# Constant TensorE products in waits, a first layer loaded in parts, and three changes of order, in a kernel of ten sublayers

### What is the reference?

```python
def rmsnorm(x, g):
    xf = x.astype(jnp.float32)
    y = xf * lax.rsqrt(jnp.mean(xf * xf, axis=-1, keepdims=True) + EPS)
    return (y * g.astype(jnp.float32)).astype(x.dtype)

def pool_delta_mixer(h, w_in, pool_w, pool_scale, conv_w, a_log, dt_bias, o_norm, w_out):
    z = h @ w_in
    u, q, k, v, gate, beta_l, alpha_l = split_cols(z, A_SIZES)      # 512 each, then 4 and 4
    y_pool = multiscale_pool(u, pool_w, pool_scale)
    y_dn = gated_deltanet(q, k, v, gate, beta_l, alpha_l, conv_w, a_log, dt_bias, o_norm)
    return jnp.concatenate([y_pool, y_dn], axis=-1) @ w_out

def _conv_ffn(h, w_up, conv_w, conv_b, w_down):
    gate, val = jnp.split(h @ w_up, 2, axis=-1)
    return (jax.nn.silu(_dwconv3(gate, conv_w, conv_b)) * val) @ w_down
```

### What was edited?

A helper issues plain float32 matmuls of constants, 256 columns each, into a bank that the next real product overwrites. It is called at the head of the by-rows product (7), around the sums of a norm (5 before them, 6 or 12 after), in the final norm (14), before the memory keys (6), in the squared-relu product (7 and 3) and around the sparse queries (3 and 3). In the first layer the first loads are cut into parts and put in another order, the convolved tiles come before the pooled ones, each step of the loop makes weight tile n + 5 before it takes the values of tile n (before: tile n + 1, from tile 4 on), and the eight-column product holds `wba` still and moves h, followed by a copy and four transposes. In the feed-forward the silu of a tile is issued one tile later. In the squared-relu product the fifth weight tile is made before the norm's row factor.

```diff
+    def keep_running(self, pe, bank, times):
+        for _ in range(times):
+            pe.matmul(self.bank(bank, 256), self.c("ident"), self.const[:, 0:256], start=True, stop=True)
...
             if norm:
-                norm.sums(pe)
+                norm.sums(pe, BANKS - 1)
...
             pe.wait_ge(*drained.at(0))
+            k.keep_running(pe, 0, 7)
...
-    def sums(self, pe):
+    def sums(self, pe, free_bank=None):
+        if free_bank is not None and self.begun < len(self.jobs):
+            self.k.keep_running(pe, free_bank, 5)
         for j in range(self.begun, len(self.jobs)):
             self.sum_of(pe, j)
+        if free_bank is not None:
+            self.k.keep_running(pe, free_bank, 6 if len(self.jobs) > 1 else 12)
...
                 self.sums(pe)
+                self.k.keep_running(pe, 7, 14)
...
-            act.wait_ge(*tables.at(32))
+            nc.scalar.preload_act_table_set(LN_AND_EXP)
+            act.wait_ge(*gain_landed.at(16))
             for t in range(KT):
-                if t % 4 == 0:
-                    act.wait_ge(*x_landed[t // 4].at(16))
+                if t % 2 == 0:
+                    act.wait_ge(*x_landed[t // 2].at(16))
                 act.activation(parts["operand_rounded"][:, t, :], k.x[:, t, 0:SEQ], ACT.Copy, scale=gain[:, t:t + 1]).then_inc(x_rounded.sem, 1)
-            round_weights(0)
+                if t == 1:
+                    round_weights(0)
...
             for n in range(tiles):
-                if 4 <= n < tiles - 1:
-                    round_weights(n + 1)
-                if n >= 5:
-                    silu(n - 5)
-            silu(11)
+                if n + 5 < tiles:
+                    round_weights(n + 5)
+                if 1 <= n <= 12:
+                    silu(n - 1)
...
             for n in range(tiles):
-                if 4 <= n < tiles - 1:
-                    cut(n + 1)
+                if n + 5 < tiles:
+                    cut(n + 5)
                 take(n)
-                if n < 4:
-
-                    for t in (2 * n, 2 * n + 1):
+                if n >= 12:
+
+                    for t in (2 * (n - 12), 2 * (n - 12) + 1):
                         dve.scalar_tensor_tensor(out=norm.like_rows(0, k.h[:, t, 0:SEQ]), in0=norm.like_rows(0, k.x[:, t, 0:SEQ]),
                                                  scalar=gain[:, t:t + 1], in1=rows[:, 2], op0=ALU.mult, op1=ALU.mult)
...
-            for t in range(TT):
-                for kt in range(KT):
-                    mm = nc.tensor.matmul(k.bank(0)[:, t * 8:t * 8 + 8], k.h[:, kt, t * P:(t + 1) * P], wba[:, kt, :],
-                                          start=(kt == 0), stop=(kt == KT - 1))
+            for kt in range(KT):
+                mm = nc.tensor.matmul(k.bank(1, SEQ, heads), wba[:, kt, :], k.h[:, kt, 0:SEQ], start=(kt == 0), stop=(kt == KT - 1))
             mm.then_inc(made.sem, 1)
             pe.wait_ge(*gate_landed)
             gate_tile(0)
+            pe.wait_ge(*ba_copied.at(1))
+            for t in range(TT):
+                mm = nc.tensor.transpose(k.bank(0)[:, t * 8:t * 8 + 8], ba_rows[:, t * P:(t + 1) * P], k.c("ident")[heads, 0:8])
+            mm.then_inc(made.sem, 1)
...
+            k.keep_running(pe, 0, 6)
             keys(0)
...
+                    if first and pos in (0, mt):
+                        k.keep_running(pe, pos, 3 if pos else 7)
...
             for m in range(1, 4):
                 cut(0, 0, m)
+            cut(0, 1, 0)
             norm.refine(dve, 0)
...
     def silu(act, chunk, m, g, bank, before):
-        if m < 2:
-            act.wait_ge(*drained.at(before + 1))
-            out = hidden_tile(chunk, m, g)
+        if 0 < m < 3:
+            act.wait_ge(*drained.at(before - G + 1))
+            out = hidden_tile(chunk, m - 1, g)
             act.activation(out, out, ACT.Silu).then_inc(gated.sem, 1)
...
-                for dst, src in ((k.vec[:, :], dram["vectors"]), (k.const[:, :], dram["consts"])):
+                sp.dma_start(k.vec[:, 0:KT], dram["vectors"][:, 0:KT]).then_inc(k.counter("first_gain_landed").sem, 16)
+                two_of_x(0)
+                sp.dma_start(ring[:, :, 0:P], chunk[:, :, 0:P]).then_inc(k.counter("first_tile_landed").sem, 16)
+                for i in range(1, 4):
+                    two_of_x(i)
+                sp.dma_start(ring[:, :, P:4 * P], chunk[:, :, P:4 * P]).then_inc(k.counter("weights_landed_0").sem, 16)
+                first["ahead"] = 1
+                for dst, src in ((k.vec[:, KT:], dram["vectors"][:, KT:]), (k.const[:, :], dram["consts"])):
                     sp.dma_start(dst, src).then_inc(k.counter("operands_landed").sem, 16)
```

More of the change, by code:

```diff
@@ L1243, in pool_delta_inputs @@
     w_rounded, w_cut = k.counter("weight_tile_rounded"), k.counter("weight_tile_cut")
-    tables, x_landed = k.counter("operands_landed"), [k.counter(f"x_landed_{i}") for i in range(2)]
+    tables, x_landed = k.counter("operands_landed"), [k.counter(f"x_landed_{i}") for i in range(4)]
+    gain_landed, tile_landed = k.counter("first_gain_landed"), k.counter("first_tile_landed")
     count = [0]
@@ L1270, in _ @@
         def _(pe):
-            pe.wait_ge(*tables.at(32))
             for n in range(tiles):
-                if n % mt == 0:
-                    pe.wait_ge(*landed[n // mt % 2].at(16 * (n // (2 * mt)) + 16))
                 pe.wait_ge(*w_cut.at(n + 1))
@@ L1289, in _ @@
                 if n == 3:
+                    pe.wait_ge(*tables.at(32))
                     norm.sum_of(pe, 0)
@@ L1298, in round_weights @@
             def round_weights(n):
-                if n % mt == 0:
+                if n == 0:
+                    act.wait_ge(*tile_landed.at(16))
+                elif n == 1 or n % mt == 0:
                     act.wait_ge(*landed[n // mt % 2].at(16 * (n // (2 * mt)) + 16))
@@ L1308, in silu @@
                 act.activation(QKV[:, j, :], QKV[:, j, :], ACT.Silu)
-            act.wait_ge(*tables.at(32))
+            nc.scalar.preload_act_table_set(LN_AND_EXP)
+            act.wait_ge(*gain_landed.at(16))
             for t in range(KT):
-                if t % 4 == 0:
-                    act.wait_ge(*x_landed[t // 4].at(16))
+                if t % 2 == 0:
+                    act.wait_ge(*x_landed[t // 2].at(16))
                 act.activation(parts["operand_rounded"][:, t, :], k.x[:, t, 0:SEQ], ACT.Copy, scale=gain[:, t:t + 1]).then_inc(x_rounded.sem, 1)
-            round_weights(0)
+                if t == 1:
+                    round_weights(0)
             round_weights(1)
-            nc.scalar.preload_act_table_set(LN_AND_EXP)
             for t in range(KT):
@@ L1343, in take @@
                 dve.wait_ge(*made.at(n + 1))
-                dst = U[:, n, :] if n < 4 else fresh
+                dst = U[:, n - 12, :] if n >= 12 else fresh
                 op = dve.tensor_tensor(norm.like_rows(0, dst), norm.like_rows(0, k.bank(n % BANKS)), rows[:, 2], ALU.mult)
                 op.then_inc(taken.sem, 1)
-                if n < 4:
+                if n >= 12:
                     return
                 dve.wait_ge(*taken.at(n + 1))
-                j = n - 4
+                j = n
                 taps = [k.v("conv_w", tap * 12 + j, 1) for tap in range(DN_CONV)]
@@ L1353, in take @@
                 dve.sem_inc(convolved.sem, 1)
-            dve.wait_ge(*tables.at(32))
+            dve.wait_ge(*gain_landed.at(16))
             for t in range(KT):
@@ L1360, in _ @@
                                          op1=ALU.subtract).then_inc(x_cut.sem, 1)
-            for n in range(5):
+                if t == 1:
+                    cut(0)
+            for n in range(1, 5):
                 cut(n)
@@ L1364, in _ @@
             dve.wait_ge(*norm.v_step.at(2))
+            dve.wait_ge(*tables.at(32))
             for n in range(tiles):
-                if 4 <= n < tiles - 1:
-                    cut(n + 1)
+                if n + 5 < tiles:
+                    cut(n + 5)
                 take(n)
-                if n < 4:
-                    for t in (2 * n, 2 * n + 1):
+                if n >= 12:
+                    for t in (2 * (n - 12), 2 * (n - 12) + 1):
                         dve.scalar_tensor_tensor(out=norm.like_rows(0, k.h[:, t, 0:SEQ]), in0=norm.like_rows(0, k.x[:, t, 0:SEQ]),
@@ L1378, in pool_delta_inputs @@
     tables.base += 32
+    gain_landed.base += 16
+    tile_landed.base += 16
+    for i in range(4):
+        x_landed[i].base += 16
     for i in range(2):
-        x_landed[i].base += 16
         landed[i].base += 32
@@ L1403, in delta_prep @@
     strip, heads = k.c("strip"), slice(0, 8)
+    ba_rows, ba_copied = k.region(16640, 512)[heads, :], k.counter("delta_columns_copied")
     made, a_step, v_step = k.counter("gates_product"), k.counter("delta_act"), k.counter("delta_dve")
@@ L1546, in _ @@
             act.wait_ge(*made.at(1))
+            nc.scalar.activation(ba_rows, k.bank(1, SEQ, heads), ACT.Copy).then_inc(ba_copied.sem, 1)
```

(23 more changed lines are left out.)

### What does the profiler show before the change?

How to read it: one execution, slowest core, us unless ns; L and a number is a source line. 1 busy time by engine, 2 the same in 40 slices (tenths; PEclk the granted TensorE clock), 3 DMA queues, 4 the chain that set the end, 5 groups by cost and what they waited for, 6 DMA issues and landing times. The chain is left out here.

```text
span 3820.9 us, 45110 instructions
## 1 busy us (share of the span) xinstructions
PE 3603.6 (94%) x18074; PEld 2783.9 (73%) x18074; DVE 1661.2 (43%) x2742; ACT 1263.7 (33%) x2193; POOL 175.8 (5%) x250
## 2 busy tenths in 40 slices
PE   7999999999999999999989999899999988989999
PEld 5577887878565778777858646688888746767777
DVE  5454543333204655433345524444443435644443
ACT  3223433232014653423241212422122435642222
POOL 1041101000100001100000000000000011000000
PEclk9899999999989999999999989999999989989999
DMA  3276321222210013122211201111122300012222
GB/s 146 89 286 232 119 81 67 88 110 88 103 44 23 1 59 130 45 88 110 110 73 45 76 0 49 40 66 66 66 70 95 125 22 23 1 45 82 89 85 85
DMA packets 30054, 307.76 MB, mean 81 GB/s; under 512 B 3843, under 2 KB 5604, under 8 KB 9157
## 3 DMA queue, kind: packets, MB, share of 16 engines
q1 hardware_dynamic: 29894, 305.52, 21.5%
HBM read 303.41 MB, written 2.10 MB: 80 GB/s over the span
## 5 line engine op out<-in xcount | busy, mean ns | idle before, releaser
L599 PE MATMUL psum<-operand_rounded,weights_rest 128*128 128x512 f32 (+1 forms) x1360 | 517.6, 381 | 28.8 <-DVE weights_rest L556 28.7
L600 PE MATMUL psum<-operand_rounded,weights_rounded 128*128 128x512 f32 (+1 forms) x1360 | 516.6, 380 | 0.0
L601 PE MATMUL psum<-operand_rest,weights_rounded 128*128 128x512 f32 (+1 forms) x1360 | 515.8, 379 | 0.0
L327 PE MATMUL psum<-operand_rounded,weights_rest 128*128 128x512 f32 (+1 forms) x1056 | 384.6, 364 | 30.0 <-DVE weights_rest L346 15.8
L328 PE MATMUL psum<-operand_rounded,weights_rounded 128*128 128x512 f32 (+1 forms) x1056 | 380.4, 360 | 0.0
L565 DVE TENSOR_TENSOR weights_rest<-ring,weights_rounded 128x1024 fp32r<-128x1024 f32 x160 | 195.9, 1224 | 420.1 <-ACT operand_rounded L536 420.0
L535 ACT ACTIVATE weights_rounded<-ring 128x1024 fp32r<-128x1024 f32 x160 | 169.1, 1057 | 449.7 <-PE psum L601 426.4
L599 PEld LDWEIGHTS psum<-operand_rounded,weights_rest 128*128 128x128 f32 x1360 | 259.7, 191 | 79.2 <-issue 31.6
L601 PEld LDWEIGHTS psum<-operand_rest,weights_rounded 128*128 128x128 f32 x1360 | 259.7, 191 | 47.6
L600 PEld LDWEIGHTS psum<-operand_rounded,weights_rounded 128*128 128x128 f32 x1360 | 259.6, 191 | 47.2
L327 PEld LDWEIGHTS psum<-operand_rounded,weights_rest 128*128 128x128 f32 x1056 | 201.9, 191 | 72.8 <-issue 35.8
(11 more groups left out here) (448 smaller groups left out, 6387.6 us busy)
## 6 DMA issues: line engine op xcount, KB each, us to landing
ring<-in_ff_w SPq DMA_DIRECT2D x32, 2048.0 KB, 7.4
ring<-in_w_mod SPq DMA_DIRECT2D x24, 2048.0 KB, 7.5
ring<-in_ffn_up SPq DMA_DIRECT2D x22, 2048.0 KB, 7.5
ring<-in_ffn_down SPq DMA_DIRECT2D x33, 1024.0 KB, 4.8
ring<-in_a_w_in SPq DMA_DIRECT2D x4, 2048.0 KB, 11.5
ring<-in_xa_wk SPq DMA_DIRECT2D x4, 2048.0 KB, 7.4
ring<-in_xa_wv SPq DMA_DIRECT2D x4, 2048.0 KB, 7.4
ring<-in_xa_wq SPq DMA_DIRECT2D x4, 2048.0 KB, 7.4
```

What stands on the lines that cost most here:

```text
L327: nc.tensor.matmul(out, rest, top_in, start=(t == 0), stop=False)
L599: nc.tensor.matmul(k.bank(m, n), rest, top_in, start=first, stop=False)
L600: nc.tensor.matmul(k.bank(m, n), top, top_in, start=False, stop=False)
L601: mm = nc.tensor.matmul(k.bank(m, n), top, rest_in, start=False, stop=last)
```

### How fast was the old version?

| quantity | value |
|---|---|
| median of 3 runs | 3822.94 us (3822.18 to 3832.19) |
| the profiled execution: its own time, its span | 3822.71 us, 3820.9 us |
| TensorE busy | 3603.6 us, 94% of the span |
| VectorE, ScalarE, GpSimd busy | 1661.2, 1263.7, 175.8 us |
| HBM read | 303.41 MB |
| mean granted clock of TensorE | 0.961 |

### What was expected?

TensorE bounds the kernel almost everywhere, so only its waits, slow clock and own work count. First layer 22 us, heads 15, silu delay 6 and fifth tile 2 total 45 us: 3778 us, range 3760 to 3800 us.

### What happened to the run time?

The edit saved 1.4% of the run time.

The changed kernel takes 3771.01 us (median of 4 runs, 3763.91 to 3772.15), the kernel before, in the same rounds, 3827.49 us. The ratio is 0.9862, with a 95% interval of 0.984 to 0.9885: 1.4% faster. The profiled execution took 3772.15 us, its span is 3770.4 us. TensorE is busy 3630.6 us, 27.0 us more than before, in a span 50.5 us shorter; its mean granted clock rose from 0.961 to 0.978.

The account below looks back on a forecast made before the run.

Parts of the forecast that it names:

- constant products at the heads: By-rows heads: constants fill waits, so real products start at full clock; about 1.5 us at some twenty heads, 15 us net.
- The strongest rival of the forecast: About 170 constant products stay at half clock; their 67 us overrun eats all gains, ending near 3845 us; slower 2%.
- The silu one tile later: Feed-forward tiles: delayed activation frees ScalarE to round the next tile; 6 us of 15.8 us waited for weight remainders.
- The fifth weight tile: Squared-relu product: the fifth tile was claimed to give 2 us more.
- The first layer: Earlier start, no waits inside, a later end and a cheaper eight-column product, together 22 us saved.
- The start: First layer: smaller load pieces, eight vector columns and early table load start TensorE near 10 us, 10 us saved.
- The 7 us of waiting inside the input product: First layer, 20 to 108 us: the new order makes weight remainders before values are taken, removing idle time, 7 us.
- The end: First layer: VectorE finishes convolved tiles and writes of h about 8 us behind TensorE, against 4.6 us idle; 3 us lost.
- The eight-column product: First layer: 16 passes of 512 columns take 7.2 us instead of 13.8; with warmer work after it, 8 us saved.

### Why the total came out right, and which terms did not

The kernel became 1.4% faster, a ratio of 0.9862 to the kernel before, against a forecast of 3778 us. That the total was right is luck: four terms missed by 5 us or more, and their errors cancelled. **The main cause is that TensorE no longer waits for the remainder of its next weight tile** in three places: in the input product of the first layer (together with its earlier start and a cheaper eight-column product), at the head of the squared-relu products, and in every weight chunk of the second feed-forward's up product. Run alone, these parts of the change saved 16.5, 13.5 and 20.3 us, 50.3 us in all. With the constant products left out of the changed kernel it took 3770.0 us, beside 3771.01 us with them.

**The step that failed: constant products at the heads were to be worth 15 us.** They were worth nothing that the runs can tell. The forecast gave 1.5 us at some twenty heads for the full clock and took the cost of overrunning the wait as small. The gain per head was right in size: a by-rows product took 43.9 us with the constants and 45.4 without. But TensorE can issue them only once the new stage has begun, 1.2 us into a pause of 2.9 us, and seven of them last 2.9 us, so the real product starts 1.2 us later. Over the nine by-rows products (ten waits, since one product waits twice) the delays and the shorter products are 14.0 us each, in sum. The squared-relu products are as long with constants as without. In two norms of the second block they ended inside a pause, and there they paid: in one the pause stayed at 4.14 us and the 16 matmuls behind it took 7.13 us instead of 9.65, in the other the gain was 1.6 us.

The strongest rival of the forecast was that the constants stay at the half clock and overrun by 67 us. At the first by-rows product they did: their 14 passes held TensorE for 5.7 us at clock 0.50, and the real product started 4.1 us later. Elsewhere they mostly ran at the full clock: a pass lasted 0.38 us at the median, 26 of the 344 over 0.5 us, 0.77 us at the most. The 3845 us of that rival also kept the 15 us for the heads, which constants at the half clock could not have returned; without them its sum is 3860 us.

**The silu one tile later was to be worth 6 us; it was worth 20.3 us.** The mechanism was the one forecast: ScalarE stood waiting for the convolution and rounded the next tile too late. The term was mis-sized twice over. Of the 15.8 us of waits in the list, 11.4 us went, not 6, since the wait recurs in every weight chunk. And a wait can cost more than it lasts: the same 1056 matmuls were busy 253.75 us before and 245.00 us with the silu delayed, 8.75 us that no list of waits shows. About 5 us of that is the slow clock: behind three of the four waits of 1.90 us seven or eight matmuls ran 0.43 us apart instead of 0.23, some 1.5 us each time. The first feed-forward, with two groups of tokens, takes twice as many matmuls a tile and gained almost nothing: its up product lasts 384.3 us before, 384.2 with the silu alone and 384.9 in the changed kernel.

The page "TensorE: Matmul & The Clock Gate" of the Trainium skill, in its section "HAM oscillation — how this bites in real kernels", describes a pattern near to this one: behind each wait of some 3 to 5 us for a DMA, the next burst of matmuls starts slow. The trace agrees in part: here waits of 1.90 us were enough, in three cases of four, and the slow stretch began only 0.35 to 1.15 us after the product had resumed. The same page's section "Back-to-back issue gap" gives the gap between isolated matmuls at the low clock as N / 1.2 ns, an estimate of 427 ns for 512 columns; the trace agrees with 0.43 us.

**The fifth weight tile was to be worth 2 us; alone it was worth 13.5 us, of which about 10 us are seen in the two squared-relu products** (4.8 and 5.0 us). The forecast priced it without a row. The list of waits before has 5.7 us in 2 for that tile, and the slow clock behind each wait adds to the price (eight matmuls 0.43 us apart): the idle time of the first product fell from 2.95 to 0.15 us and its busy time by 2.0 us. The 13.5 us are less certain than the 10, with an interval of 10 to 19 us.

**The first layer was to be worth 22 us; it was worth 16.5 us alone, and 18.5 us at the end of its stage in the profile of the changed kernel.** Its terms:

- The start was to come 10 us earlier, and came 4.8 us earlier (20.0 to 15.2 us). The forecast looked at the bytes ahead of the first product. What releases ScalarE is the end of the block of loads: its first instruction waits 10.29 us, for the meeting at the end of that block, although the first two tiles of x had landed at 6.3 us and the first weight tile at 8.1 us. The queue's own timeline shows SyncE still issuing loads: the rest of the vectors took it 2.98 us. And the table load, meant to come early, stands behind the same release. From that release to the first matmul it is another 4.9 us, for the table load, two tiles of x, the weight tile and its remainder. Released at 6.3 us, the product would by this estimate have started at about 11 us.

The start of the changed kernel, first the issues of SyncE ("SPq"), then ScalarE (start, us, line, operation, count, idle before):

```profile
5.40 2.98 SPq L3970 DMA_DIRECT2D vec<-in_vectors  x1
8.43 0.43 SPq L3970 DMA_DIRECT2D const<-in_consts  x1
8.90 0.98 SPq L195 DMA_DIRECT2D ring<-in_a_w_in  x1
```

```profile
10.29 1.28 ACT L1322 ACT_TABLE_LOAD   x1 [10.29 <-PEq L3953]
11.59 1.33 ACT L1327 ACTIVATE rounded<-x_all,vec 128x512 fp32r<-128x512 f32 x2
```

- The 7 us of waiting inside the input product went as forecast: TensorE is busy 90.90 us of the 90.90 us from 15.2 to 106.1 us. The product ends 12.6 us earlier.
- The end was to cost 3 us more, and cost 2.3 us more: the pause of TensorE ahead of the eight-column product, in which VectorE finishes two convolved tiles and the writes of h, is 6.90 us, against 4.62 us.
- The eight-column product was to take 7.2 us and takes 8.80 us instead of 13.80, for it begins at the slow clock behind the pause of 6.90 us (clock 0.54 from 113.0 to 117.0 us, 1.00 from there to 121.7); with the gate tile behind it, 7.13 us instead of 9.86, that is 7.7 us where 8 were forecast. The lead grows from 10.3 us at the start of the preparation, which this product opens, to 18.5 us at its end.

So the total of 45 us was near the measured 52 us (3822.82 us, the median of 14 runs of the kernel before, less 3771.01; 56.5 us against the four of its own rounds) because two terms that were too large (15 us for the clock at the heads, 5 of the 22 us for the start) were offset by two that were too small (silu, fifth tile).

### What carries over to other kernels?

A wait of TensorE can cost more than the list of waits says, as 8.75 us of busy time beside 11.25 us of idle time did here: look at the busy time of the same matmuls behind it. A queue of an in-order engine should never hold what the bottleneck needs next behind something that waits for a third engine; delay the second, or make the first ahead. Filling a wait with constant products paid here only where they ended inside it; where they overran it by 1.2 us, the delay ate the gain. Removing the wait gave far more.

### What did the runs show of the hardware that was not expected?

**The same matmuls met the slow clock in one profile and not in another.** The stage of the sparse attention's compressed keys isn't touched by the change. In the kernel before and in the changed kernel without constant products it is the same 586 matmuls:

```profile
1031.00:1184.00 153.00, 152.62 (x586) 91.78 (x586) 15.88 (x32) 33.54 (x59) 7.52 (x16) 0.90 0.11 42
```

```profile
1007.00:1147.00 140.00, 138.24 (x586) 84.06 (x586) 15.91 (x33) 34.00 (x59) 7.52 (x16) 1.00 0.12 45
```

The first to last matmul takes 152.8 us at clock 0.90 and 138.4 us at clock 1.00, 14.4 us apart; in the changed kernel it is 151.2 us at clock 0.91. That is nearly the 15 us forecast for all the constants, from a stage that has none inside, and may be why the kernel without them ran at 3759.8 and 3763.82 us twice and at 3776.19 and 3776.22 us twice (mean clock 0.969 in the two shorter ones, 0.963 and 0.964 in the others); only the execution of 3763.82 us has a profile. Setting that stage aside in both profiles, and the short one ahead of it that differs by 1.8 us the other way, the changed kernel leads by 2.5 us, which would be the constants' worth; whether they keep that, or whether they have anything to do with the clock of that stage, stays open.

**A table load of 1.28 us on ScalarE was on TensorE's path** in every second wait of the second feed-forward (1.90 us against 0.62 us, in turn). The page "ScalarE: Activation LUTs" of the Trainium skill, section "What ACT_TABLE_LOAD costs", gives 1283 ns for the load, which the trace matches, and a drain of some 1380 ns with each switch; here the wait grew by 1.28 us only, and the silu starts 1.29 us after the load's start, on a ScalarE that had stood idle for 5.82 us. The measurement decides: of that drain nothing is seen on this path. In the changed kernel the load is still there, and TensorE no longer waits for it.
